# Own completion counters for each V load of the dilated attention, and scores one step ahead in the memory attention

### Which function is being tuned?

```
proj = jnp.einsum('ntd,de->nte', h, w_in)              # pool | q | k | v
attn = dilated_attention_prompt(q, k, v)               # 8 heads x 128
    for w, d in ((128, 1), (512, 4), (2048, 16)):      # window, dilation
        # keys and values with stride d, softmax in a band; the three branches
        # are combined by their softmax denominators
x = x + rmsnorm(jnp.einsum('nte,ed->ntd', mixed, w_out), g_mix_post)
x = x + rmsnorm(memory_attention(rmsnorm(x, g_mem_pre), mem_k, mem_v, w_xq, w_xo), g_mem_post)
    s = jnp.einsum('nthd,nmhd->nhtm', q, mem_k) * (MEM_HEAD_DIM ** -0.5)   # 4 heads, 256 memory rows
    p = jax.nn.softmax(s, axis=-1)
    o = jnp.einsum('nhtm,nmhd->nthd', p, mem_v)
x = x + rmsnorm(squared-ReLU MLP, hidden 8192)
```

### What was edited?

It has two parts. In the dilated attention each of the three transfers of a V buffer gets a resource and a lane of its own, and a batch depends only on the resource of the rows that it reads; `realias` is called for the new resources ahead of the loads, and back again for buffer B at the end. In the memory attention a step is cut into `xS` (scores and exponentials) and `xPV` (the rest), and `xS` of the next step is written ahead of `xPV` of this one.

```diff
         self.realias(self.mkv_tmp, [r_vA] + r_pT + r_rden)
-        r_vbuf = [[r_vA], [self.wres[1], self.wres[2]]]
-        l_v = [S.lane("vbufA"), S.lane("vbufB")]
+        r_vAp = [Res("vA_nat"), Res("vA_d4"), Res("vA_d16")]
+        r_vBp = [Res("vB_nat"), Res("vB_d4"), Res("vB_d16")]
+        self.realias([r_vA], r_vAp)
+        self.realias([self.wres[1], self.wres[2]], r_vBp)
+        r_vbuf = [r_vAp, r_vBp]
+        l_v = [[S.lane("vbufA%d" % i) for i in range(3)], [S.lane("vbufB%d" % i) for i in range(3)]]
...
-            S.dma("sp", vbuf[b][:, 0:16, :], vsrc.rearrange("(b p) c -> p b c", p=128), reads=all_vs, writes=wr, lane=l_v[b])
+            S.dma("sp", vbuf[b][:, 0:16, :], vsrc.rearrange("(b p) c -> p b c", p=128), reads=all_vs, writes=[wr[0]], lane=l_v[b][0])
...
-                        ubatches.append((smm, pvs, mask4, 256))
+                        ubatches.append((smm, pvs, mask4, 256, 0))
...
-                        batches.append(dict(unit=unit, h=h, q0=q0, ob=ob, db=db, r_vb=r_vb, first=(bi == 0), last=(bi == len(ubatches) - 1),
+                        batches.append(dict(unit=unit, h=h, q0=q0, ob=ob, db=db, r_vb=[r_vb[ub[4]]], first=(bi == 0), last=(bi == len(ubatches) - 1),
...
-        self.att_tmp = [r_vA] + r_pT + r_rden
+        self.realias(r_vBp, [self.wres[1], self.wres[2]])
+        self.att_tmp = [r_vA] + r_vAp + r_pT + r_rden
...
+        xS(0)
+        for nb in range(len(iters)):
+            if nb + 1 < len(iters):
+                xS(nb + 1)
+            xPV(nb)
```

More of the change, by code:

```diff
@@ L867, in load_v @@
             wr = r_vbuf[b]
-            S.dma("sp", vbuf[b][:, 0:16, :], vsrc.rearrange("(b p) c -> p b c", p=128), reads=all_vs, writes=wr, lane=l_v[b])
+            S.dma("sp", vbuf[b][:, 0:16, :], vsrc.rearrange("(b p) c -> p b c", p=128), reads=all_vs, writes=[wr[0]], lane=l_v[b][0])
             S.dma("sp", vbuf[b][:, 16:32, :].rearrange("p (r b) c -> p r b c", r=4),
-                  vsrc.rearrange("(b l r) c -> l r b c", l=128, r=4), reads=all_vs, writes=wr, lane=l_v[b])
-            S.dma("sp", vbuf[b][:, 32:48, :], vsrc.rearrange("(l r) c -> l r c", r=16), reads=all_vs, writes=wr, lane=l_v[b])
+                  vsrc.rearrange("(b l r) c -> l r b c", l=128, r=4), reads=all_vs, writes=[wr[1]], lane=l_v[b][1])
+            S.dma("sp", vbuf[b][:, 32:48, :], vsrc.rearrange("(l r) c -> l r c", r=16), reads=all_vs, writes=[wr[2]], lane=l_v[b][2])
         load_v(0)
@@ L907, in phase_att @@
                                 pvs.append((vb[:, 16 + r4 * 4 + blk, hc], validp if blk < 2 else ones, slice(col, col + 128), slice(r4, 512, 4)))
-                        ubatches.append((smm, pvs, mask4, 256))
+                        ubatches.append((smm, pvs, mask4, 256, 1))
                     smm = []; pvs = []
@@ L914, in phase_att @@
                     m16b = m16[:, hf * 32:(hf + 1) * 32].unsqueeze(1).to_broadcast([128, 16, 32])
-                    ubatches.append((smm, pvs, m16b, 32))
+                    ubatches.append((smm, pvs, m16b, 32, 2))
                     for bi, ub in enumerate(ubatches):
-                        batches.append(dict(unit=unit, h=h, q0=q0, ob=ob, db=db, r_vb=r_vb, first=(bi == 0), last=(bi == len(ubatches) - 1),
+                        batches.append(dict(unit=unit, h=h, q0=q0, ob=ob, db=db, r_vb=[r_vb[ub[4]]], first=(bi == 0), last=(bi == len(ubatches) - 1),
                                             hp=hp, smm=ub[0], pvs=ub[1], mask=ub[2], shape3=ub[3]))
@@ L1286, in phase_xa @@
         ones = self.cb("ones")
[L1287 to L1309, removed]
@@ new lines, in phase_xa, with xS @@
+        iters = [(hh, lo, hi) for hh in range(4) for (lo, hi) in [(0, 384), (384, 768), (768, 1024)]]
+        def xS(nb):
+            hh, lo, hi = iters[nb]
+            n = hi - lo
+            p = pT2[nb % 2]; r_p = r_pT2[nb % 2]
+            for kt in range(2):
+                bk = (nb % 2) * 2 + kt
+                S.op("pe", "matmul", dict(out=self.banks[bk][:, 0:n], lhsT=self.memKT[:, hh, kt * 128:(kt + 1) * 128], rhs=self.q2T[:, hh, lo:hi],
+                                          start=True, stop=True), reads=[self.r_memKT, self.r_q2T[hh]], writes=[self.bres[bk]])
+                S.op("act", "activation", dict(out=p[:, kt, 0:n], in_=self.banks[bk][:, 0:n], func=AF.Exp, scale=scale),
+                     reads=[self.bres[bk]], writes=[r_p])
@@ new lines, in xPV @@
+        def xPV(nb):
+            hh, lo, hi = iters[nb]
+            n = hi - lo
+            p = pT2[nb % 2]; r_p = r_pT2[nb % 2]
+            ob = 4 + (nb % 2); db = 6 + (nb % 2)
+            for kt in range(2):
+                S.op("pe", "matmul", dict(out=self.banks[ob][:, 0:n], lhsT=self.memV[:, kt, hh * 128:(hh + 1) * 128], rhs=p[:, kt, 0:n],
+                                          start=(kt == 0), stop=(kt == 1)), reads=[self.r_memV, r_p], writes=[self.bres[ob]])
+            for kt in range(2):
+                S.op("pe", "matmul", dict(out=self.banks[db][:, 0:n], lhsT=ones, rhs=p[:, kt, 0:n], start=(kt == 0), stop=(kt == 1)),
+                     reads=[self.r_const, r_p], writes=[self.bres[db]])
+            rd = rd2[nb % 2]; r_rd = r_rd2[nb % 2]
+            S.op("dve", "reciprocal", dict(out=rd[:, 0:n], in_=self.banks[db][:, 0:n]), reads=[self.bres[db]], writes=[r_rd])
+            S.op("dve", "tensor_tensor", dict(out=self.o2T[:, hh, lo:hi], in0=self.banks[ob][:, 0:n], in1=rd[:, 0:n], op=ALU.mult),
+                 reads=[self.bres[ob], r_rd], writes=[self.r_o2T[hh]])
```

### What did one profiled run look like?

The page is one execution under the profiler, slowest core; times in us unless marked ns, Lnnn a source line. Parts: engine busy times, 40 slices in busy tenths (PEclk is TensorE's granted clock), DMA queues, the critical chain, the costliest instruction groups (busy, mean ns, idle before and its releaser), DMA issues.

```text
span 2323.6 us, 30537 instructions; the slowest of 8 cores (2306.1 to 2323.6 us)
## 1 busy us (share of the span) xinstructions
PE 1826.7 (79%) x10838; PEld 978.3 (42%) x10940; DVE 897.5 (39%) x1227; ACT 451.3 (19%) x842; POOL 496.7 (21%) x594
## 2 busy tenths in 40 slices
PE   2888897885477379627354899999999999999993
PEld 1344444532366224214122555555555555555541
DVE  0443432443044630262734104444333333334478
ACT  0223221112133123242133140000000000000011
POOL 0000000000166300380155211111111111111128
PEclk9999998887699679858577999999999999999997
DMA  9323435113522543421221433333333333333336
GB/s 174 108 71 113 145 89 104 38 34 85 140 74 56 83 117 73 104 78 36 38 91 73 91 73 73 73 73 73 73 64 59 59 62 63 64 68 73 73 103 224
DMA packets 59260, 195.61 MB, mean 84 GB/s; under 512 B 7209, under 2 KB 38057, under 8 KB 46163
## 3 DMA queue, kind: packets, MB, share of 16 engines
q0 software_dynamic: 12960, 110.19, 25.7%
q1 hardware_dynamic: 46151, 83.46, 10.5%
HBM read 273.00 MB, written 30.81 MB: 131 GB/s over the span
## 4 chain that ended last, share of the span: by engine, by line
PE 67%; POOL 9%; DVE 7%; issue 5%; DMA 5%; ACT 5%; DVEq 0%; POOLq 0%; ACTq 0%; SPq 0%
PE bank L74 67%; POOL smalls L74 4%; POOL x L74 4%; DMA cs_t<-cs_prev 2%; POOL pT L74 2%; ACT junk L74 1%; DMA vbufA<-vs_scr 1%; ACT pT L74 1%; ACT rl L74 1%; DVE h2T L74 1%; DVE hb L74 1%; DVE x L74 1%; DMA wr<-w_in_l 1%; DVE stage L74 1%; DMA mxin<-memx 1%
## 5 line engine op out<-in xcount | busy, mean ns | idle before, releaser
L74 DVE TENSOR_TENSOR x<-x,bank 128x512 f32<-128x512 f32 x540 | 370.3, 686 | 617.5 <-PE bank L74 604.5
L74 PE MATMUL bank<-h2T,wr 128*128 128x384 bf16 (+1 forms) x3264 | 502.4, 310 | 25.3 <-ACT rl L74 19.7
L74 PE MATMUL bank<-wr,hid 128*128 128x512 bf16 (+1 forms) x2256 | 503.0, 382 | 18.7 <-DVE x L74 16.1
L74 PEld LDWEIGHTS bank<-h2T,wr 128*128 128x128 bf16 x3264 | 314.4, 98 | 214.1 <-issue 63.7
L74 PEld LDWEIGHTS bank<-wr,hid 128*128 128x128 bf16 (+1 forms) x2304 | 221.7, 97 | 297.5 <-issue 35.0
L74 POOL TENSOR_TENSOR hid<-rl 128x384 bf16<-128x384 f32 (+1 forms) x192 | 145.3, 757 | 774.6 <-ACT rl L74 755.7
L74 ACT ACTIVATE rl<-bank 128x384 f32<-128x384 f32 (+1 forms) x192 | 80.7, 454 | 826.3 <-PE bank L74 779.9
L74 PE MATMUL bank<-wr,hT 128*128 128x512 bf16 (+1 forms) x905 | 209.5, 385 | 12.1 <-DMA wr<-w_in_l 10.4
L74 PEld LDWEIGHTS bank<-wr,hT 128*128 128x128 bf16 (+1 forms) x928 | 88.2, 97 | 116.2 <-issue 18.2
L74 POOL TENSOR_SCALAR smalls<-smalls 128x1 f32<-128x1 f32 (+1 forms) x109 | 54.3, 498 | 385.9 <-ACT junk L74 313.2
L74 PE MATMUL bank<-wr,mixed 128*128 128x512 bf16 (+1 forms) x564 | 126.3, 383 | 0.9 <-issue 0.3
(11 more groups left out here) (149 smaller groups left out, 1522.1 us busy)
## 6 DMA issues: line engine op xcount, KB each, us to landing
wr<-w_ff_l POOLq DMA_DIRECT2D x32, 2048.0 KB, 17.1
wr<-w_in_l POOLq DMA_DIRECT2D x8, 2048.0 KB, 32.0
xin<-xp SPq DMA_DIRECT2D x8, 1024.0 KB, 5.1
xin<-xm SPq DMA_DIRECT2D x8, 1024.0 KB, 5.0
wr<-w_out_l POOLq DMA_DIRECT2D x4, 2048.0 KB, 14.8
exin<-xm SPq DMA_DIRECT2D x8, 1024.0 KB, 5.9
x_scr<-x SPq DMA_DIRECT2D x8, 1024.0 KB
fxin<-x_scr SPq DMA_DIRECT2D x8, 1024.0 KB, 7.6
```

The costliest lines, as they stand in the source:

```text
L74: fn = (lambda h, meth=meth, kw=dict(kw or {}): getattr(h, meth)(**kw))
```

### How fast was the old version?

| | us |
|---|---|
| median of 3 runs | 2323.24 |
| lowest and highest run | 2321.78, 2325.72 |
| the profiled execution | 2324.61 |
| its span on the slowest core, core 4 | 2323.6 |
| spans of the other cores | 2306.1 to 2321.1 |

### What was predicted before the run?

PE's 32.0 us wait for three serial vbufA loads was taken as the bound; on the slowest core -15.0 + 0.2 + 0 + 0 = -14.8 us gave a median of 2308.4 us, own range 2304 to 2312, stated range 2304 to 2317.

### Faster or slower?

About level: a run takes 0.41% less time than it did.

| | us |
|---|---|
| median before, 10 runs beside the new ones | 2323.56 |
| median after, 9 runs | 2314.30 |
| ratio, 95% interval | 0.9959, 0.9949 to 0.9970 |
| profiled execution after | 2314.11 |
| its span on the slowest core, core 3 | 2313.1 |

The change saves 9.5 us (0.41% of 2323.56; 7.0 to 11.9 by the interval). The prediction had the direction and, inside its range, the time, but it expected 14.8 us: a third of the gain is missing. Some executions of every kernel here take several per cent longer, with the cores of one die or both at a lower granted clock; the ratios leave them out, and the medians of the table would not change without them by more than 0.2 us.

What follows compares the result with a forecast made beforehand.

Steps and rivals of the forecast that it cites:

- rival (a): Dilated attention start: second and third V loads land late, costing up to 8.9 us, 2317 us in all; chance 0.12.
- What bounds this stretch: Dilated attention start: PE's 32.0 us wait for vbufA sets the end; a us saved there is one at the end.
- The landing unchanged at 17.1 us: First vbufA load still lands 17.09 us after issue, at 611.71 us, so PE starts 15.0 us earlier.
- rival (b): Six V loads share the queue and land together, PE starting 3 to 6 us later; about 2328 us; chance 0.06.
- rival (c): SP's queue gets more packets per turn against w_out; gain up to 24 us, 2299 us; chance 0.04 shared with another rival.
- Second load +0.2, third 0, clock 0: First attention unit: PE waits 0.2 us for the second V load, none for the third; slow-clock cost stays unchanged.
- The later loads hidden: Dilated attention: vbufB and the loads after units 3 and 7 stay covered, costing PE nothing.
- The wait at the end of the attention 0: Sample attention start: cache loads begin 1.6 us later but stay covered; cost 0, without that cover up to 1.6 us.
- Part 2 at 0: Memory attention: removing PE's exponential waits gains 0, between -1.3 and +0.5 us, because DVE's work covers them.
- Rival (d): Memory attention reordering gains the 10.1 us PE waited, giving 2298 us; chance 0.04 shared with another rival.
- Its variant: SP issues each V load only after the previous landed; PE waits 5.2 us at PV(2), 0.9 at PV(4); 2314 us.
- (e): Attention start: nothing gained, V loads being only the last of several things PE waited for; 2323 us; chance 0.04.

Runs made afterwards that it cites:

- Experiment 3: Changed kernel with vbufB loads issued after the first unit: 2315.07 us; or with second and third V loads each issued only once the previous landed: 2318.02 us.
- experiments 1: Each part alone against the kernel before: split V loads with old memory attention order, 2313.11 us; new memory attention order with old V loads, ratio 0.9997.
- experiment 7: Changed kernel with memory attention reciprocals cut to 32 columns: 2310.38 us in the old order of scores and PV, ratio 0.9881 in the new.
- the second kernel of experiment 3: Changed kernel, PE still waiting for each V load apart, but SP issuing second and third only when the one before has landed: 2318.02 us, ratio 0.9980.

### Why was the prediction right, and where it was not?

The time, 2314.3, lies outside the forecast's own 2304 to 2312; it is inside the stated range because that took in rival (a). Of what is missing only the late second and third load are of (a)'s kind. The rest came from terms that the sum had at nothing, so that the range held the time is in part luck.

- **What bounds this stretch: right.** PE's 32.0 us for `vbufA` were cause and not company: taking 13 us out of them took 10 out of the end.
- **PE starts when the first load lands: right. The landing unchanged at 17.1 us: wrong.** This is the term that was mis-sized most. It was argued from one load that had another queued behind it, in a stretch without `w_out` and on a core looked at alone. It measured 18.6 on core 3 and up to 20.7 on the others, 2.4 us more in the mean of the late cores. Experiment 3 shows that issuing the loads at once is the cause; whether by the core's own queue, as rival (b) had it, or by the neighbour's, as the rows make likelier, is open. (b) put the first load off by 18 to 22 us; it was really 1.5 to 3.
- **Order kept: right.** Rival (b) in its full size would have had the six loads land together; they landed 4.9 and 5.3 us apart. **No more packets a turn: right**, rival (c) fell. In the forecast 332 packets were waiting; after the change 2064 - 1288 = 776 of the first load and the whole of the next were, by 600 us, and the turns stayed one for one (104 to 105). The Trainium skill, "DMA: Bandwidth & Descriptors", section "Queues, rings and completion order", has turns of 9 to 17 descriptors; this trace doesn't show them, and the measurement decides.
- **Second load +0.2, third 0, clock 0: wrong**: the first unit is 1.9 us longer, not 0.2. The loads took 4.9 and 5.3 us at the queued rates that the forecast put at 3.6 to 4.3, so both came 1.1 to 1.2 us late. The clock was priced as if PE would run through; on core 3 it rose earlier than before, fell at these waits, and rose again. At 598 us the old wait had also lasted 3 us and not 4, as it began 32.04 us ahead of 626.91; nothing hung on that.
- **The later loads hidden: right as to waits** (none for `vbufB`), but the later units are 1.3 us longer in sum (136.8 against 135.4 in the mean), a term that the sum didn't have.
- **The wait at the end of the attention 0: wrong**, +0.8 in the mean and 2.7 at most. The forecast moved the cache loads to the last PV (+1.6) and left 0.5 us of cover; they moved by 2.6, since the way from PE over SP's no-ops to POOL takes time as well. "Up to 1.6" was the bound given, and core 4 exceeded it.
- **Part 2 at 0, with most of PE's waits going from ACT to DVE: right**, shown by experiments 1 and 7. Rival (d), its 10 us, fell; experiment 7 tells that it is real once DVE is short.
- **Rival (a)**, two late loads for up to 8.9 us, was true in kind and a quarter of that in size (2.3 us). Its variant, loads issued only when the one before has landed, is the second kernel of experiment 3: on its slowest core PE waited 5.35 us at PV(2) and 0.94 at PV(4), where the prediction had 5.2 and 0.9, but the time was 2318, not 2314. (e) fell.

On core 3 against core 4 before the terms add up: 13.4 (32.3 - 18.9) less 2.6 (148.2 - 145.6) less 1.1 (9.98 - 8.84) are 9.7 of the 10.5 us between the two spans; the rest lies in later stages and in 0.2 us of arrival.

### What carries over to other kernels?

Before a joint wait is split, see what the transfer queued first shares the engines with: here moving one 2 MB weight load was worth 12 us behind the split of all V loads, which by itself gave 9.5, and both together with an earlier issue 27. Take away the issuer's waits and the consumer's waits together: alone they gave 1.4 us, which is not clear of no change, and 4.4. And a wait that disappears is worth nothing while another engine is busy throughout the stage, as DVE was for 33.6 of 33.8 us; but it may be worth more than its length once that engine is free, as here, where the granted clock was 1.00 instead of 0.59 without the waits.

### What was not expected of the hardware?

- SP is held while it issues. With two loads of 2048 packets in its queue, the issue of the third took 15.56 us on core 3, until 613.5 us, where an issue into an empty queue took 0.38 us. Whatever stands behind it on SP waits; here that was only `vbufB`.
- Loads queued at once on both cores of a pair came with a first load that landed 1.5 to 3 us later on the core that arrived second, though no core sends the other anything; two cores of a pair that issued their first loads within 0.5 us, with nothing queued behind them, had them 19.0 and 20.4 us after issue instead of 16.4 to 17.0. That it is the neighbour's traffic is the likelier reading and not shown.
- A wait of 2 us in a stretch of matmuls went with a clock that fell from 1.00 back to 0.50 (the stretches of core 3 above), and in the memory attention with short reciprocals, in the old order, waits of about 1 us in each step went with a clock of 0.59 in the mean of the stage.
- A release that goes from PE over a no-op of SP to POOL takes time of its own: DVE, which waits for the last PV directly, started 1.00 us ahead of POOL, which waits for it over SP (761.45 and 762.45 in the rows above).
